# Where the first norm's gain and bias are applied in a fused transformer layer

## The diff under test

VectorE normalises without gain and bias. ScalarE applies both to each transposed 128-feature block, as a scale and a bias for each partition, and writes the block twice: rounded (`act_hi`) and whole (`x1_whole`, in buffers that are free then); VectorE subtracts the two. Steps are of 128 features, and the two first matmuls of a block wait for the high part alone. The dummy activation that loads the Silu table stands behind the last of these blocks. GpSimd multiplies and adds the gain and bias rows to `y` for the second residual, in groups 5 to 8 of the feed-forward stage. The load of these rows moves from step `turn 17` to `ln1`. Fewer dummy matmuls are run.

```diff
-WARM_START, WARM_LN, WARM_TURNS = 44, 56, (10, 8, 0, 0)
+WARM_START, WARM_LN, WARM_TURNS = 44, 44, (6, 0, 0, 0)
 QUANTA = 4
+RESIDUAL_FROM = 5
...
-    s += [("o", 6), ("o", 7), ("ln1",), ("x1", 0), ("x1", 1), ("x1lo", 0)]
+    s += [("o", 6), ("o", 7), ("ln1",), ("x1", 0)]
...
-            s += [("gu", 0, 0), ("x1", 2), ("x1lo", 1), ("gu", 0, 1), ("x1", 3), ("x1lo", 2), ("gu", 0, 2),
-                  ("x1lo", 3), ("gu", 0, 3)]
+            for part in range(4):
+                s += [("x1lo", 2 * part), ("gu", 0, part, 0)] + [("x1", part + 1)] * (part < 3)
+                s += [("x1lo", 2 * part + 1), ("gu", 0, part, 1)]
...
         if u[0] in ("gu", "wd"):
-            return max(steps.index(("x1lo", 3)), min(uses[n]) - 9)
+            return max(steps.index(("x1lo", KC - 1)), min(uses[n]) - 9)
...
+        def x1_whole(k):
+
+            return (h_t, silu_t)[k // 4][:, k // 2 % 2, k % 2 * P:(k % 2 + 1) * P]
...
-                elif st == ("turn", 17):
+                elif what == "ln1":
 
                     sp.wait_ge(z_read_dve, 8)
                     load_rows(0, (ln1_g, ln1_b))
...
+                elif what == "silu" and RESIDUAL_FROM <= a[0] < RESIDUAL_FROM + 4:
+
+                    part = a[0] - RESIDUAL_FROM
+                    cols = slice(part * GW, (part + 1) * GW)
+                    pool.wait_ge(x1_turned, part + 1)
+                    pool.wait_ge(rows_loaded[0], 32)
+                    pool.wait_ge(silu_done, a[0] + 1)
+                    pool.tensor_tensor(y[:, cols], y[:, cols], ln_rows[:, 0, cols], ALU.mult).then_inc(x1_scaled, 1)
+                    pool.wait_ge(x1_scaled, 2 * part + 1)
+                    pool.tensor_tensor(y[:, cols], y[:, cols], ln_rows[:, 1, cols], ALU.add).then_inc(x1_scaled, 1)
...
-                    if n == 0:
+                elif what == "x1lo":
+
+                    k = a[0]
+                    part, at = k // 2, k % 2 * P
+                    act.wait_ge(x1_turned, part + 1)
+                    if k == 0:
+                        act.wait_ge(small_loaded, 64)
+                    turned = ps[:, X1_BANK + part, at:at + P]
+                    gain, bias = ln1_cols_t[:, 0, k:k + 1], ln1_cols_t[:, 1, k:k + 1]
+                    act.activation(act_hi[:, k, :], turned, ACT.Identity, scale=gain, bias=bias).then_inc(x1_hi, 1)
+                    act.activation(x1_whole(k), turned, ACT.Identity, scale=gain, bias=bias).then_inc(x1_full, 1)
+                    if k == KC - 1:
 
                         act.activation(table_t[:, :], eps_t[:, :], ACT.Silu)
-
-                elif what == "x1":
-                    part = a[0]
-                    act.wait_ge(x1_turned, part + 1)
-                    act.activation(act_hi[:, 2 * part:2 * part + 2, :],
-                                   ps[:, X1_BANK + part, 0:GW].rearrange("p (k n) -> p k n", k=2), ACT.Copy)\
-                       .then_inc(x1_hi, 1)
...
                 elif what == "ln1":
                     sums(0, O_BANKS, [DONE["o", KC - 2], DONE["o", KC - 1]])
+                    inverse_std(0)
 
                 elif what == "x1":
                     part = a[0]
-                    normalised(0, slice(part * GW, (part + 1) * GW), part == 0)
+                    cols = slice(part * GW, (part + 1) * GW)
+                    dve.tensor_scalar(y[:, cols], y[:, cols], mv[:, 0:1], std[:, 1:2], ALU.subtract, ALU.mult)\
+                       .then_inc(ln_done, 1)
 
                 elif what == "x1lo":
-                    part = a[0]
-                    at = (slice(None), slice(2 * part, 2 * part + 2), slice(None))
-                    dve.wait_ge(x1_hi, part + 1)
-                    dve.tensor_tensor(act_lo[at],
-                                      ps[:, X1_BANK + part, 0:GW].rearrange("p (k n) -> p k n", k=2),
-                                      act_hi[at].bitcast(F32), ALU.subtract).then_inc(x1_lo, 1)
+                    k = a[0]
+                    dve.wait_ge(x1_full, k + 1)
+                    dve.tensor_tensor(act_lo[:, k, :], x1_whole(k), act_hi[:, k, :].bitcast(F32),
+                                      ALU.subtract).then_inc(x1_lo, 1)
...
                 elif what == "ln2":
                     sums(1, [Y_BANK, Y_BANK + 1], [DONE["down", 2 * GROUPS - 2], DONE["down", 2 * GROUPS - 1]])
+                    dve.wait_ge(rows_loaded[1], 32)
+                    dve.wait_ge(ln_stats, 2)
...
-                    if g == 0:
-                        pe.wait_ge(x1_lo, part + 1)
-                    elif part == 0 and g >= 3:
+                    if part == 0 and g >= 3:
                         pe.wait_ge(h_done, g - 2)
-                    for j in range(2):
+                    for j in a[2:] or range(2):
                         k = 2 * part + j
-                        op = product(ps[:, g % 3, :], (act_hi[:, k, :], act_lo[:, k, :]),
-                                     chunk(weight("gu", g, part), j, HALF), k == 0, k == KC - 1)
+                        x, w = (act_hi[:, k, :], act_lo[:, k, :]), chunk(weight("gu", g, part), j, HALF)
+                        if g:
+                            op = product(ps[:, g % 3, :], x, w, k == 0, k == KC - 1)
+                            continue
+                        pe.wait_ge(x1_hi, k + 1)
+                        pe.matmul(ps[:, 0, :], x[0], w[0], start=k == 0, stop=False)
+                        pe.matmul(ps[:, 0, :], x[0], w[1], start=False, stop=False)
+                        pe.wait_ge(x1_lo, k + 1)
+                        op = pe.matmul(ps[:, 0, :], x[1], w[0], start=False, stop=k == KC - 1)
                     op.then_inc(done, 1)
```

More of the change, by code:

```diff
@@ L221, in plan @@
         elif what == "gu":
-            used = [st]
+            used = [st[:3]]
         elif what == "down":
@@ L362, in layer @@
 def layer(nc, w_start, w_feat, w_v0, w_v, w_out, w_gu, w_down, xt, x_own, seen, blank, f_bias, conv_w, rel_bias,
-          ln1_g, ln1_b, ln2_g, ln2_b, out):
+          ln1_cols, ln1_g, ln1_b, ln2_g, ln2_b, out):
     tab_scr = nc.dram_tensor("tab_scr", [4, TAB], F32, kind="Internal").ap()
@@ L389, in layer @@
         table_t = sb(persistent, "table_t", [P, 1])
+        ln1_cols_t = sb(persistent, "ln1_cols_t", [P, 2, KC])
         x_raw = sb(head_start, "x_raw", [P, KC, S])
@@ L485, in layer @@
         x1_turned, x1_hi, x1_lo = sem("x1_turned"), sem("x1_hi"), sem("x1_lo")
+        x1_full, x1_scaled = sem("x1_full"), sem("x1_scaled")
         silu_done, h_done = sem("silu_done"), sem("h_done")
@@ L600, in small_loads @@
                 sp.dma_start(seen_t[:, :], seen).then_inc(small_loaded, 16)
+                sp.dma_start(ln1_cols_t[:, :, :].rearrange("p a k -> p (a k)"), ln1_cols).then_inc(small_loaded, 16)
             for st in SCHEDULE:
@@ L852, in _ @@
                 elif what in ("ln1", "ln2"):
-                    n = int(what == "ln2")
-                    act.wait_ge(ln_stats, n + 1)
+                    act.wait_ge(ln_stats, 1 + int(what == "ln2"))
                     act.activation(std[:, 0:1], mv[:, 1:2], ACT.Sqrt, bias=eps_t[:, 0:1]).then_inc(ln_std, 1)
-                    if n == 0:
-                        act.activation(table_t[:, :], eps_t[:, :], ACT.Silu)
-                elif what == "x1":
-                    part = a[0]
-                    act.wait_ge(x1_turned, part + 1)
-                    act.activation(act_hi[:, 2 * part:2 * part + 2, :],
-                                   ps[:, X1_BANK + part, 0:GW].rearrange("p (k n) -> p k n", k=2), ACT.Copy)\
-                       .then_inc(x1_hi, 1)
+                elif what == "x1lo":
[9 more added lines that the diff above has]
+                    if k == KC - 1:
+                        act.activation(table_t[:, :], eps_t[:, :], ACT.Silu)
                 elif what == "silu":
                     g = a[0]
-                    act.wait_ge(done, DONE["gu", g, 3])
+                    act.wait_ge(done, DONE["gu", g, 3] if g else DONE["gu", 0, 3, 1])
                     if g >= 2:
@@ L904, in sums @@
                     dve.wait_ge(own_loaded, 16)
-                dve.wait_ge(rows_loaded[n], 32)
+                else:
+                    dve.wait_ge(x1_scaled, 8)
                 for half, cols in enumerate(halves):
@@ L914, in sums, with inverse_std, normalised @@
                 dve.bn_aggr(mv[:, :], stats[:, :, :]).then_inc(ln_stats, 1)
-            def normalised(n, cols, first):
-                g, b = ln_rows[:, 2 * n, cols], ln_rows[:, 2 * n + 1, cols]
+            def inverse_std(n):
+                dve.wait_ge(ln_std, n + 1)
+                chain(dve.reciprocal(std[:, 1:2], std[:, 0:1]))
+            def normalised(cols):
+                g, b = ln_rows[:, 2, cols], ln_rows[:, 3, cols]
                 centred[0] += 1
-                dve.wait_ge(ln_stats, n + 1)
                 dve.scalar_tensor_tensor(out=y[:, cols], in0=y[:, cols], scalar=mv[:, 0:1], in1=g,
                                          op0=ALU.subtract, op1=ALU.mult).then_inc(y_centred, 1)
```

(28 more changed lines are left out.)

## The program it belongs to

```python
def layer_norm(x, g, b):
    xf = x.astype(jnp.float32)
    mu = jnp.mean(xf, axis=-1, keepdims=True)
    var = jnp.mean(jnp.square(xf - mu), axis=-1, keepdims=True)
    y = (xf - mu) * lax.rsqrt(var + LN_EPS) * g.astype(jnp.float32) + b.astype(jnp.float32)
    return y.astype(x.dtype)
...
def swiglu_ffn(x, w_gate, w_up, w_down):
    return (jax.nn.silu(x @ w_gate) * (x @ w_up)) @ w_down
...
        x = layer_norm(DN_ALPHA * x + mix, ln1_g[layer], ln1_b[layer])
        ffn = swiglu_ffn(x, w_gate[layer], w_up[layer], w_down[layer])
        x = layer_norm(DN_ALPHA * x + ffn, ln2_g[layer], ln2_b[layer])
```

## Where the time went without the edit

| | before |
|---|---|
| median of 3 runs | 342.04 us (326.66 to 355.85) |
| the profiled execution's own time | 324.98 us |
| its span, slowest core | 323.2 us |
| TensorE matmul busy | 309.9 us (96%) |
| VectorE busy | 200.4 us (62%) |
| ScalarE busy | 190.1 us (59%) |
| GpSimd busy | 129.6 us (40%) |
| moved by DMA | 63.85 MB |

### One profiled run, no edit

The page is one execution under the profiler, slowest core; times in us unless marked ns, Lnnn a source line. Parts: engine busy times, 40 slices in busy tenths (PEclk is TensorE's granted clock), DMA queues, the critical chain, the costliest instruction groups (busy, mean ns, idle before and its releaser), DMA issues.

```text
span 323.2 us, 5218 instructions; the slowest of 8 cores (322.2 to 323.2 us)
## 1 busy us (share of the span) xinstructions
PE 309.9 (96%) x1904; PEld 269.4 (83%) x1904; DVE 200.4 (62%) x318; ACT 190.1 (59%) x291; POOL 129.6 (40%) x83
## 2 busy tenths in 40 slices
PE   6899999999999999999999999899999999999991
PEld 6678999888889899888889999788788888888880
DVE  1680558347445662245646435667999888888746
ACT  3664696545536742556444737645977777777640
POOL 4875354628767496525501994950000000000000
PEclk9999999999999999999999999999999999999998
DMA  7997650042862522933434497895799999999911
GB/s 163 315 325 258 209 170 2 0 132 67 198 164 93 130 67 76 249 80 124 130 90 162 123 308 217 289 293 213 207 314 331 347 326 337 318 317 345 304 43 65
DMA packets 18770, 63.85 MB, mean 198 GB/s; under 512 B 2480, under 2 KB 2480, under 8 KB 18744
## 3 DMA queue, kind: packets, MB, share of 16 engines
q1 hardware_dynamic: 18744, 63.51, 63.3%
HBM read 62.94 MB, written 0.56 MB: 196 GB/s over the span
## 4 chain that ended last, share of the span: by engine, by line
PE 83%; DVE 6%; ACT 4%; issue 2%; DMA 2%; POOL 2%; SPq 0%; DVEq 0%; ACTq 0%; POOLq 0%
PE ps L1120 23%; PE ps L1122 22%; PE ps L1121 22%; PE ps L1142 4%; PE ps L1264 3%; PE ps L1281 2%; DMA x_raw<-xt 2%; PE ps L1141 1%; PE ps L1233 1%; PE ps L1232 1%; PE ps L1160 1%; POOL w_lo L716 1%; ACT w_hi L756 1%; DVE x_t L937 1%; PE ps L1341 1%
## 5 line engine op out<-in xcount | busy, mean ns | idle before, releaser
L716 POOL TENSOR_TENSOR w_lo<-raw,w_hi 128x1024 fp32r<-128x1024 f32 (+1 forms) x23 | 56.9, 2482 | 44.3 <-ACT w_hi L756 44.0
L1120 PE MATMUL ps<-w_hi,x_t 128*128 128x256 f32 (+1 forms) x192 | 54.6, 285 | 0.1
L1122 PE MATMUL ps<-w_hi,x_t 128*128 128x256 f32 (+1 forms) x192 | 54.0, 281 | 0.0
L1121 PE MATMUL ps<-w_lo,x_t 128*128 128x256 f32 (+1 forms) x192 | 53.8, 280 | 0.0
L1120 PE MATMUL ps<-x_t,w_hi 128*128 128x512 f32 x96 | 39.5, 411 | 1.3 <-DVE x_t L937 1.0
L1122 PE MATMUL ps<-x_t,w_lo 128*128 128x512 f32 x96 | 37.7, 393 | 0.0
L1121 PE MATMUL ps<-x_t,w_hi 128*128 128x512 f32 x96 | 37.7, 393 | 0.0
L1120 PEld LDWEIGHTS ps<-w_hi,x_t 128*128 128x128 f32 x192 | 36.3, 189 | 0.4 <-DVE v_parts L973 0.3
L756 ACT ACTIVATE w_hi<-raw 128x1024 fp32r<-128x1024 f32 (+1 forms) x29 | 30.2, 1055 | 10.8 <-PE ps L1122 6.8
L1121 PEld LDWEIGHTS ps<-w_lo,x_t 128*128 128x128 f32 x192 | 36.2, 188 | 0.1
L1122 PEld LDWEIGHTS ps<-w_hi,x_t 128*128 128x128 f32 x192 | 36.2, 188 | 0.0
(11 more groups left out here) (141 smaller groups left out, 730.0 us busy)
## 6 DMA issues: line engine op xcount, KB each, us to landing
raw<-w_gu SPq DMA_DIRECT2D x18, 512.0 KB, 9.8
raw_late<-w_gu SPq DMA_DIRECT2D x17, 512.0 KB, 11.1
raw<-w_feat SPq DMA_DIRECT2D x16, 512.0 KB, 4.5
raw_more<-w_gu SPq DMA_DIRECT2D x9, 512.0 KB, 11.9
raw_more<-w_down SPq DMA_DIRECT2D x9, 512.0 KB, 11.6
raw<-w_out SPq DMA_DIRECT2D x8, 512.0 KB, 3.3
raw<-w_down SPq DMA_DIRECT2D x7, 512.0 KB, 13.0
raw_late<-w_down SPq DMA_DIRECT2D x6, 512.0 KB, 10.8
```

The source lines that it names most:

```text
L716: pool.tensor_tensor(lo, raw, hi.bitcast(F32), ALU.subtract).then_inc(lo_pool, 1)
L1120: pe.matmul(dst, w[0], v[0], start=first, stop=False)
L1121: pe.matmul(dst, w[0], v[1], start=False, stop=False)
L1122: return pe.matmul(dst, w[1], v[0], start=False, stop=last)
```

## Forecast, written ahead of the run

TensorE was taken as the feed-forward stage's bound, with DMA engines also at their limit. Transposes 2.5 us later, not won back, gave 324.98 + 2.5 = 327.5 us; range 324.5 to 344, chance within 2% 0.86.

## On the chip

New time over old: 1.0148, so slower.

| | before | after |
|---|---|---|
| median of 8 runs | 334.17 us (324.98 to 355.85) | 346.24 us (329.98 to 347.16) |
| ratio | | 1.0148, 95% interval 1.011 to 1.0186 |

The medians hold executions in which some cores, mostly cores 6 and 7, ran at a lower granted clock; they occur with both kernels, the ratio leaves them out, and 1.0148 of 325 us is 4.8 us. The change makes the kernel slower by about 1.5%.

What follows compares the result with a forecast made beforehand.

Steps and rivals of the forecast that it cites:

- ScalarE's order of work behind the norm: Ahead of the first hidden group: activations, table load, splits, low parts, then product with silu; transposes 2.5 us later, at 230.6.
- the low parts: VectorE's two subtractions behind the weight splits: 2.53 us, ending at 230.2, with the splits running from 226.8 to 228.8.
- ScalarE's table load: Silu table load behind the sixteen activations: 1.28 us plus 0.2 for its dummy activation, before hidden under the norm.
- GpSimd's eight operations: Eight short GpSimd operations, said to lie in a stage where it had nothing to do.
- the moved row loads: Row loads moved in the kernel: they fill DMA time and free nothing that TensorE waited for.
- the 3 us of idle time: TensorE idle for 3 us before the transposes of the first hidden group, with no later idle time to win it back.
- the end of the first product: Feed-forward's first product: starts 1.0 us earlier, loses 0.36 to a transpose pair and 0.15 waiting, ends about 0.5 earlier.
- the term of the sixteen activations: ScalarE behind the first norm: sixteen 128x128 activations, each up to 0.31 us, for four of 0.37 to 0.39; end near 225.3.
- the clock, put at nothing in the sum: TensorE's clock falling in the idle 3 us, named as the way to be over 2% slower; chance of slower 0.11.

## Review

### Why the prediction was right in direction and too small

**The main cause.** The change is slower, 1.0148 of before, because the first product with silu comes later: TensorE waits 3.04 us for it (0.21 before), its transposes stand 16.15 us behind the output projection instead of 12.52 (all such times are counted from the first dummy matmul behind the projection), and TensorE, busy without a break behind that, cannot give the 3.6 us back. Behind the wait the granted clock fell to 0.50 for about 3 us on three of the four cores read, and these ended 1.3 to 1.5 us later than the one whose clock stayed up. With the two weight splits put behind silu, the wait was all but gone (0.4 us, transposes at 13.14 us); from that dummy matmul to the end seven of its cores took 109.5 to 110.7 us, less than the 111.1 to 112.6 of the change but more than the 107.5 to 107.9 before it, since the same edit delays all later splits. With the wait filled by dummy matmuls and otherwise kept, the clock stayed at 1.00 and the ratio was 1.0122. With the table load put back ahead, and the shorter wait filled, it was 1.0066.

**Right: where it acts.** The prediction said that the loss comes from ScalarE's order of work behind the norm (the sixteen activations, then the Silu table load, then two splits, with VectorE's product in order behind the low parts) and that the stage has no slack to absorb it. Each link is in the trace. From the end of the activations (225.82) to the transposes (231.14) it took 5.3 us, as forecast. Within it, the forecast had the low parts end 3.4 us behind the start of the splits, where the rows before give 3.7; they took 3.5, so this slip did no harm. ScalarE's table load, moved behind the norm's activations in the old kernel and with nothing else changed, costs what it was priced at (1.28 and 0.2 us): the transposes come 1.55 us later, and with the wait filled the ratio is 1.0045.

**Right: what is harmless.** GpSimd's eight operations cost TensorE nothing: in the 60 us in which they run it is busy for all 60.00 with 267 matmuls, as before. Nor do the moved row loads: behind the projection TensorE waits 3.0 us for the first product with silu, 0.3 each for the first normalised features and the first rounded block, and for nothing else. The fewer dummy matmuls did not let the clock fall: it is 1.00 from 213 to 228 us.

**Right in part by luck: the 3 us of idle time.** The forecast of 3 us was met by 3.04, but both of its ends were forecast too early: the end of the first product by 1.3 us and the transposes by 1.1.

Two steps made the sum too small, by about the same amount.

**Wrong: the term of the sixteen activations.** They were sized at up to 0.31 us each, from an activation of the same shape and of plain copying, with their end at 225.3. They measured 0.45 to 0.47, and a pair of the two starts 0.7 us apart from the next. What was missed is that these take scale and bias as columns of a tile. Reading from the matmuls' output buffer `ps` is not what makes them long, since the four activations before read it too and took 0.37 to 0.39 us for twice the elements; no run separates the columns from the change of function (Identity instead of Copy). The Trainium skill, page "ScalarE: Activation LUTs", section "What `ACT_TABLE_LOAD` costs", gives 186 ns plus 0.833 ns for each element of a row with immediate operands, and about 93 ns more for each column operand; for 128 elements with two of them an estimate from this is 0.48 us, and the trace agrees within 0.03.

The sizes then add up along a loop that the prediction had treated as a stream: transposes, the rounded copy, the whole copy, VectorE's subtraction, the last matmul of the block. The next transposes stand in TensorE's order behind that block. The transposes come 1.99 us apart (219.87, 221.87, 223.86), against 1.62 before the change (221.76 and 223.38). So the first product of the stage took 7.60 us instead of 6.11, and ended 0.8 us later than before instead of 0.5 earlier, although it started 0.70 us earlier (1.0 forecast). The last activation ended at 225.82, 10.83 us behind the projection; forecast were 9.7. That 1.1 us is what the 3.63 measured has over the 2.5 forecast. How much of it is the length of the activations and how much the loop is read from the trace, and no run changed either alone.

**Wrong: the clock, put at nothing in the sum.** The prediction named a fall of the clock only as the way to be slower by over 2%, and left it out of its sum. It was a part of the loss, and smaller than 2%: 8 matmuls instead of 14 in the 3 us behind the wait on one core, none lost on another, which is 1.3 to 1.5 us on each core whose clock fell. By the ratios of whole runs (1.0148, and 1.0122 with the wait filled) it is 0.8 us, but their intervals overlap.

From the dummy matmul to the end a core took 107.5 to 107.9 us before and 112.4 to 112.6 after where its clock fell: 3.5 us from the later transposes and 1.3 to 1.5 from the clock, about the 4.8 us measured; 2.5 was forecast. The stated range of 324.5 to 344 us holds the three executions in which no core fell below a mean clock of 0.98 (329.98 to 331.37), and the ratio lies within the 2% to which it gave most of its chances. But the forecast change was only about half of the measured one, and the median of all runs, 346.24, lies above the range, because cores 6 and 7 had mean clocks of 0.900 to 0.905 in five of eight executions.

### What to carry to other kernels

Taking work off the chain to the first matmul is worth only what the whole stretch up to the next fixed point gains: follow the receiving engine to its next obligation (here table load, splits, silu) before counting a gain. Price an activation by its kind of operands as well as by its shape, and where one engine's result is split block by block, price the loop through all engines and not each engine's sum. Where TensorE must wait in a dense stage, fill the wait with dummy matmuls: here 44 of them took the ratio from 1.0148 to 1.0122, and 24 of them went with 327 us instead of 338 in a kernel whose wait was 1.53 us (measured on different chips).

### What the hardware showed that was not expected

What the granted clock does behind a wait of TensorE in a dense stage is no matter of its length alone. The wait of 3.04 us was followed by 0.50 for some 3 us and then by 1.00 on cores 0, 2 and 3, by no fall on core 1, and on cores 4 and 5 of the other die, in the same execution, by 0.50 to 0.75 and from 240 us on by 0.82. In four of the eight executions of that kernel one pair of cores, 2 and 3 or 4 and 5, had such mean clocks of 0.937 to 0.943. The shorter waits, of 1.53 us (table load put back ahead) and 1.76 us (table load moved late in the kernel before), were followed in the two profiled executions by full clock for about 4 us and then by 0.81 to the end, on eight and on six cores. In all 10 executions of the two kernels four to eight cores had mean clocks near 0.94, which cost 10 us and more. With the same waits filled by dummy matmuls it happened in none of 19, on another chip. On the chip of the 10 it happened on cores 0 to 5 in none of 5 executions of the changed kernel with its wait filled, in none of 4 with its wait all but removed and in none of 11 of the kernel before. Cores 6 and 7 tell less: they had mean clocks of 0.905 to 0.926 in some executions of the kernel before, and of 0.941 in one of the changed kernel with its wait filled. Why the shorter wait does it on more cores than the longer is open: the traces count each core's time from its own first instruction, so they do not show which cores waited at the same moment.

The Trainium skill, page "TensorE: Matmul & The Clock Gate", section "Seeing it yourself", describes a peak-current limiter that takes a whole die to 13/16 of the clock, and the 0.81 of the traces agrees with that level. It says that three cores with dense matmuls on a die are enough to bring it on. Here the traces differ: in the profiled executions of the kernel before and of the changed kernel with its wait filled, all eight cores ran dense matmuls at 1.00 from 240 to 300 us; and in one execution cores 0 and 1 had a mean clock of 0.939 and 0.941 while cores 2 and 3 of their die had 0.996 and 0.993.

The table load took 1.28 us, began 0.02 us behind the activation ahead of it, and the next one began 1.30 us after the load did. The Trainium skill, page "ScalarE: Activation LUTs", section "What `ACT_TABLE_LOAD` costs", gives the load the same length and adds a drain of 1.38 us; no such time is in this trace.
